# Expert queues dealt by number of blocks in place of expert number, in a mixture-of-experts decoder layer

**Profile.** How to read it: one execution, slowest core, us unless ns; L and a number is a source line. 1 busy time by engine, 2 the same in 40 slices (tenths; PEclk the granted TensorE clock), 3 DMA queues, 4 the chain that set the end, 5 groups by cost and what they waited for, 6 DMA issues and landing times. The chain is left out here.

```text
span 1327.5 us, 19154 instructions
## 1 busy us (share of the span) xinstructions
PE 1185.8 (89%) x5813; PEld 500.1 (38%) x5813; DVE 440.0 (33%) x1094; ACT 214.3 (16%) x437; POOL 136.7 (10%) x155
## 2 busy tenths in 40 slices
PE   3999999888949999799999989998999998999682
PEld 1443444446613444233333333333333333333230
DVE  2112132274402547523232322232323322232265
ACT  1200100453300011111111111111111111111100
POOL 2000000000002001011111111111111111111100
PEclk9999999987979999899999989999999999999986
DMA  9965100471997100689988999899899779786492
GB/s 324 403 257 193 66 2 34 176 218 33 299 293 300 53 20 0 278 317 379 370 310 337 404 417 399 296 397 385 321 395 399 283 291 420 285 313 236 159 427 106
DMA packets 65772, 351.64 MB, mean 265 GB/s; under 512 B 11586, under 2 KB 11586, under 8 KB 32278
## 3 DMA queue, kind: packets, MB, share of 16 engines
q1 hardware_dynamic: 48766, 309.93, 61.2%
q0 software_dynamic: 15680, 37.05, 7.3%
q10 hardware_dynamic: 1240, 3.78, 0.7%
HBM read 336.03 MB, written 34.13 MB: 279 GB/s over the span
## 5 line engine op out<-in xcount | busy, mean ns | idle before, releaser
L1342 PE MATMUL psum<-sb_stream,sb_convg 128*64 128x512 f32 x1664 | 378.0, 608 | 25.0 <-DMA sb_stream<-w_exp_up 22.7
L1342 PEld LDWEIGHTS psum<-sb_stream,sb_convg 128*64 128x64 f32 x1664 | 120.0, 140 | 239.4 <-issue 237.3
L1368 PE MATMUL psum<-sb_stream,sb_hbuf 128*64 128x512 f32 x832 | 190.0, 598 | 0.0
L1478 POOL DMA_INDIRECT expert_rows<-sb_attn,sb_row x52 | 52.2, 1005 | 544.5 <-DVE sb_token L1302 288.5
L1748 DVE TENSOR_TENSOR sb_hbuf<-psum,sb_hbuf 128x256 f32<-128x256 f32 x53 | 22.5, 424 | 232.3 <-ACT sb_hbuf L1535 232.3
L1368 PEld LDWEIGHTS psum<-sb_stream,sb_hbuf 128*64 128x64 f32 x832 | 55.1, 136 | 95.4 <-issue 89.3
L1776 DVE TENSOR_SCALAR sb_attn<-psum,sb_now_gate 128x512 f32<-128x512 f32 x52 | 39.1, 751 | 149.0 <-PE psum L1368 149.0
L614 PE MATMUL psum<-sb_hT,sb_stream 128*128 128x512 f32 x192 | 86.4, 606 | 1.7 <-DMA sb_stream<-w_in 1.7
L678 PE MATMUL psum<-sb_stream,sb_hT 128*128 128x512 f32 x192 | 86.2, 606 | 0.0
L1535 ACT ACTIVATE sb_hbuf<-psum 128x256 f32<-128x256 f32 x53 | 20.3, 383 | 390.7 <-PE psum L1342 389.4
L1316 PEld LDWEIGHTS psum<-sb_cst,sb_work 128*128 128x128 f32 x424 | 51.3, 194 | 43.0 <-issue 43.0
(11 more groups left out here) (307 smaller groups left out, 1040.4 us busy)
## 6 DMA issues: line engine op xcount, KB each, us to landing
sb_stream<-w_exp_gate SPq DMA_DIRECT2D x65, 1024.0 KB
sb_stream<-w_exp_up SPq DMA_DIRECT2D x65, 1024.0 KB
sb_stream<-w_exp_down SPq DMA_DIRECT2D x65, 1024.0 KB, 10.3
sb_stream<-w_ada SPq DMA_DIRECT2D x12, 2048.0 KB, 18.5
sb_stream<-expert_rows SPq DMA_DIRECT2D x7, 2048.0 KB, 19.5
sb_stream<-w_in SPq DMA_DIRECT2D x6, 2048.0 KB, 14.9
sb_stream<-cache_k SPq DMA_DIRECT2D x8, 1024.0 KB, 22.8
sb_stream<-cache_v SPq DMA_DIRECT2D x8, 1024.0 KB, 17.9
```

Of the source, the lines that this page charges most:

```text
L1342: last = pe.matmul(psum[lo:lo + LANE, 0, :].rearrange("p (a n) -> p a n", a=2), xT[:, k, lo:lo + LANE], gu[j][:, k, :, :], start=(k == 0), ...
L1368: last = pe.matmul(psum[lo:lo + LANE, 4 + n, :], hidT[:, k, lo:lo + LANE], dn[j][:, k, n * 512:(n + 1) * 512], start=(k == 0), stop=(k == 1))
L1478: pool.indirect_dma_start(expert_rows, bass.IndirectOffsetOnAxis(ap=row[:, u, :], axis=0), out[:, u, :], None, bounds_check=last_expert_ro ...
```

**Starting point.**

- median of 3 runs: 1329.36 us (1325.12 to 1339.55)
- profiled execution, its own time: 1329.67 us
- its span: 1327.5 us
- mean granted TensorE clock: 0.956
- TensorE busy (PE): 1185.8 us, 89%
- VectorE busy (DVE): 440.0 us, 33%
- gate and up multiplications of the experts (L1342): 378.0 us busy, x1664
- down multiplications of the experts (L1368): 190.0 us busy, x832
- moved by DMA: 351.64 MB, 265 GB/s in the mean

**Computes.**

```python
sizes = jnp.bincount(e_flat, length=N_EXPERTS)          # tokens of each expert
def expert_block(args):
    tb, gb, e = args                                    # tokens, gates, expert
    xb = h[tb]
    hid = jax.nn.silu(xb @ w_exp_gate[e]) * (xb @ w_exp_up[e])   # 1024x256 each
    return (hid @ w_exp_down[e]) * gb[:, None].astype(h.dtype)   # 256x1024
...
routed = jnp.zeros_like(h).at[tok].add(outs.reshape(m_rows, d))
```

**Change tried.** In `queues`, blocks of experts that have two or more blocks (`many`) are numbered first, in the order of their experts, and after them the experts of one block (`few`). Each expert's first block number (`starts`) and the number behind its last (`stops`) come from two running sums in place of one. The expert of a block is looked up as the one whose `starts` and `stops` enclose it, and a number past the last block is replaced by that of the last. The four queues still take a quarter each of the new numbering. The loop, the loads and the buffers stay as they are.

```diff
-                    ends = running(erun[0], erun[1], 96, nblk)[..., 32:]
-                    step(v.tensor_tensor(first, ends, nblk, ALU.subtract))
-                    step(v.tensor_scalar(first, first, float(LANE), 1.0, ALU.mult, ALU.add))
+                    single, few, many, starts, stops = (sel[:, n, :] for n in range(NT))
+                    of_many, total, last_block = (gsum[:, n:n + 1] for n in range(3))
+                    step(v.tensor_scalar(single, nblk, 1.5, None, ALU.is_lt))
+                    step(v.tensor_tensor(few, nblk, single, ALU.mult))
+                    step(v.tensor_tensor(many, nblk, few, ALU.subtract))
+                    ends = running(erun[0], erun[1], 96, many)[..., 32:]
+                    step(v.tensor_tensor(starts, ends, many, ALU.subtract))
+                    step(v.tensor_copy(of_many, ends[:, NE - 1:NE]))
+                    ends = running(erun[0], erun[1], 96, few)[..., 32:]
+                    step(v.tensor_tensor(few, ends, few, ALU.subtract))
+                    step(v.tensor_tensor(total, of_many, ends[:, NE - 1:NE], ALU.add))
+                    step(v.scalar_tensor_tensor(few, few, of_many, single, ALU.add, ALU.mult))
+                    step(v.tensor_tensor(many, starts, single, ALU.mult))
+                    step(v.tensor_tensor(starts, starts, many, ALU.subtract))
+                    step(v.tensor_tensor(starts, starts, few, ALU.add))
+                    step(v.tensor_tensor(stops, starts, nblk, ALU.add))
+                    step(v.tensor_scalar(last_block, total, -1.0, None, ALU.add))
+                    step(v.tensor_scalar(first, starts, float(LANE), 1.0, ALU.mult, ALU.add))
...
-                    step(v.tensor_scalar(cnt[:, 0:TRIPS], cst[:, C_TRIP:C_TRIP + TRIPS], ends[:, NE - 1:NE], None, ALU.is_lt))
+                    step(v.tensor_scalar(cnt[:, 0:TRIPS], cst[:, C_TRIP:C_TRIP + TRIPS], total, None, ALU.is_lt))
...
                     for n in range(2):
                         at = blkf[:, n:n + 1]
                         step(v.tensor_scalar(at, cst[:, C_MOD:C_MOD + 1], tripf, cst[:, C_DIV + n:C_DIV + n + 1], ALU.mult, ALU.add))
-                        step(v.tensor_scalar(cnt, ends, at, None, ALU.is_le))
+                        step(v.tensor_tensor(at, at, last_block, ALU.min))
+                        step(v.tensor_scalar(cnt, stops, at, None, ALU.is_gt))
+                        step(v.scalar_tensor_tensor(cnt, starts, at, cnt, ALU.is_le, ALU.mult))
+                        step(v.tensor_tensor(cnt, cnt, cst[:, C_IOTA:C_IOTA + NE], ALU.mult))
                         step(v.tensor_reduce(at, cnt, AX.X, ALU.add))
-                    step(v.tensor_scalar(blkf, blkf, float(NE - 1), None, ALU.min))
```

**Estimate beforehand.** The prediction took TensorE (640 us unhindered) and DMA (some 580 us) as close limits of the expert loop; 1329 us less 15 for the loop plus 6 for `queues` made 1320, forecast as 1321 us, 1308 to 1340 eight times in ten.

**Outcome.** Run time went down by 1.1%.

| | before | after |
|---|---|---|
| median | 1332.4 us (4 runs) | 1313.92 us (4 runs, 1311.19 to 1316.49) |
| ratio | | 0.9891, 95% interval 0.9849 to 0.9933 |
| profiled execution, span | 1327.5 us | 1313.4 us |
| mean granted clock | 0.956 | 0.961 |
| first to last start of a gate-and-up multiplication | 568.5 to 1232.7: 664.2 us | 571.3 to 1219.1: 647.8 us |

The change made the kernel 1.1% faster, 14.5 us by the ratio. In the two profiled executions the expert loop is 16.4 us shorter. It starts 2.8 us later although the table's stage began 2.5 us earlier (at 521.0 us against 523.5): from the first operation of the table to the loop it takes 50.3 us in place of 45.0. The earlier start is chance: in the eight profiled executions of this document that operation starts anywhere from 520.8 to 531.4 us, whatever the order of the experts.

A forecast was written before the change was run, and what follows sets the result against it.

The forecast's parts named there:

- Two limits close together: Expert loop: TensorE needs 640 us for 52 unhindered steps; DMA needs some 580 us for 240 MB at 414 to 419 GB/s.
- loads that hurt only in bunches: Expert loop: loads fit on average; bunched, they make TensorE wait 22.7 us, and windows together lose about 27 us.
- The loss of the second half: Second half of the expert loop after the change: 8 to 15 us lost, with both queues 2 and 3 always loading last.
- The gain of the loop: Expert loop: about 15 us gained because bunches of loads become rarer.
- The figure of 35 to 40: Routing of the expert loop: estimated number of experts having one block, more than the 26 of queue 3.
- The table: `queues`, before the loop: 24 more dependent VectorE operations at 0.25 us, plus 6 us.
- The sum: Whole kernel: 1329 us, less 15 us for the loop, plus 6 us for `queues`, gives 1320 us.
- its three outcomes: Whole kernel: faster by over 1% 0.33, within 1% 0.50, slower by over 1% 0.17.
- The other side: Last half of the loop falls behind one to two us a trip, pauses lower the clock: 1340 us; no separate chance given.

**Why the prediction held.**

**Main cause.** The kernel is faster because the same 65 loads of expert weights (3.15 MB each) are spread more evenly over the 52 steps of the expert loop, so that TensorE waits 11.5 us for them in place of 22.7 us, and loses less clock behind the waits. With the order alone put back (and the longer computation of the numbering on VectorE kept) the kernel took 1.0041 of the time before; with the change's order it took 0.9891. The order is thus worth 1.5%, 20 us, give or take 7 us by the two intervals. The loops of one profiled execution each differ by less, 659.4 us with the order put back against 647.8 us.

**Two limits close together, and loads that hurt only in bunches.** The prediction had the loop at 640 us without waits for weights, and 27 us lost to them. With all loads after the first left out, the loop took 629.6 us from its first to its last gate-and-up multiplication against 664.2 us before. The mechanism was right and the loss was larger, 34.6 us: 22.7 us of waits and 11.9 us more in which TensorE was busy, at matmuls that ran slower. A step without waits takes 12.2 us (629.6 us for 51 steps and the 7 us of gate-and-up multiplications of the last), where the prediction read 12.3 us off a full window of 221 instructions; full windows have 220 to 232.

**What the new order does.** Forecast were 35 to 40 experts of one block, both last queues loading in every trip of the last 10 to 13, some 2.8 loads a trip there, and almost no loss in the first half. The routing has 38 such experts; both queues load in the last 12 trips, with 32 loads (2.67 a trip); up to 940 us TensorE was busy in 359.7 of 360 us from 580 on, and all five waits come later. The loss of the second half was put at 8 to 15 us; the loop after is 18.2 us longer than that without loads, 3 us more than the upper end. The gain of the loop was put at 15 us: 16.4 us between the two profiled executions, 20 us by the medians. Both losses were taken too small, the one before by more: 27 us for 34.6.

The figure of 35 to 40 had a weaker ground than the prediction gives it. It concluded from 42 us without a gate load, over three steps, that some experts have three blocks or more. By the sequence of loads only two steps lie without a load in that gap, one for each pair of queues, and experts of two blocks do that as well. That nine experts have three blocks or more is so, but the gap doesn't show it; the estimate came out by luck in part.

**The table** (the numbering of the blocks on VectorE). Put at 24 operations of 0.25 us, plus 6 us on the path to the loop. Measured with the order left as it was: 1.0041 (1.0006 to 1.0076), 5.4 us; the trace shows 5 us from the table's first operation to the loop. VectorE's chain was the path there, as read; TensorE gained a wait of 4.0 us for the table. VectorE had some slack all the same: behind the table it waited 2.07 us for TensorE before, and 0.40 us after.

**The sum.** 1329 - 15 + 6 = 1320 us against 1313.9 us, or 14.5 us less than before by the ratio where 9 were forecast. In the profiled executions the span is 14.1 us shorter: 16.4 us by the loop, less 5.3 us by the table, and 3 us by an earlier start of the table's stage and a shorter end, which no run ties to the change. So the sum's two terms were 1.4 and 0.7 us off there, and the rest of the distance to 14.5 us is no larger than what one set of runs of the kernel before differs from another (medians of 1327.9 to 1332.4 us). The forecast time, 1321 us, has the measured one in its range of 1308 to 1340; but of its three outcomes it held "within 1%" the likeliest, with 0.50, and what came, 1.1% faster, lies just inside the one with 0.33.

**The other side.** The fear was that the last half falls behind by one to two us a trip, so that the loop loses as much as before, 1340 us in all. The rate came true: the loop after lost 18.2 us to the loads, nearly all in the last 12 trips, 1.5 us a trip. But the loop before had lost 34.6 us, so this left a gain. A time of 1340 us was measured for another order: experts 9 to 63 first and 0 to 8 last, which has the loads more bunched, took 1340.5 us, 1.0101 of before.

**What did not explain it.** Another order as such: with the experts of odd number last the kernel took 1.0037 of before, no gain. The same experts apart, but first: 0.9961, about half the gain, and 96 instructions fewer than with the change (570 against 666) were done in the loop's first 120 us, where 16 lanes load in ten steps against 13. And experts of one block need not be apart at all: a mere rotation of the old order (53 to 63 first) took 0.9933. Nor is the number of stretches of four steps with seven loads or more the whole measure: the order with nine of them (odd numbers last) waited 24.7 us, that with eight (9 to 63 first) 28.6 us. How much of each is due to which bunch wasn't taken apart.

**What to carry to other kernels.**

Where transfers and arithmetic each nearly fill a loop, count the transfers over every few steps, not over the loop: the order in which equal work is dealt was worth from -1.5% to +0.6% here with the bytes unchanged. Putting the items that never share a load in a queue of their own makes one part of the traffic constant; leave the heaviest stretch for later than the loop's start, where every queue loads anyway (that the start is what makes the difference is argued here, not shown). And price such an order with its table: a chain of 24 small dependent operations ahead of the loop took back 5 us of the 20.

**What the runs showed of the hardware.**

A long wait costs more than its length. In the kernel after, TensorE waits 3.49 us for weights, and the 32 multiplications behind the wait take 8.78 us, where the same 32 took 7.09 us at the loop's start (timeline of TensorE: start us, us busy, count, idle before):

```profile
571.26 7.09 PE L1342 MATMUL psum<-sb_stream,sb_convg 128*64 128x512 f32 x32 [1.50 <-ACT sb_convg L1322]
```

```profile
952.40 8.78 PE L1342 MATMUL psum<-sb_stream,sb_convg 128*64 128x512 f32 x32 [3.49 <-DMA sb_stream<-w_exp_up]
```

Not every wait does this: behind one of 2.58 us in the kernel before, the 32 multiplications took 7.09 us.

```profile
655.64 7.09 PE L1342 MATMUL psum<-sb_stream,sb_convg 128*64 128x512 f32 x32 [2.58 <-DMA sb_stream<-w_exp_up]
```

Against the loop without loads, the kernels before and after lost 11.9 and 6.7 us beside their 22.7 and 11.5 us of waits, half as much again and more. The longest such multiplication took 1112 ns after and 1116 ns before, the median 592 ns; without loads the longest took 643 ns. That is the lower of the clock's two levels (1.2 in place of 2.4 GHz) for a short time, granted after TensorE had stood idle: the granted clock is 0.96 in the window of 940 to 980 us with that wait, and 1.00 from 580 to 940 us, where TensorE was busy. The Trainium skill, "TensorE: Matmul & The Clock Gate", "Part 1: The HAM clock gate", has 1.2 GHz as the state of an idle array; the trace agrees.

DMA moved up to 420 GB/s, mostly weights from HBM to SBUF, in windows of 40 us in which its engines were busy throughout (419 in the window 1100 to 1140 us of the kernel before, 420 in one of the kernel with experts 9 to 63 first). Busy engines don't always give that rate: 398 GB/s in the window 1060 to 1100 us of the kernel after, at a share of 1.01. The Trainium skill, "DMA: Bandwidth & Descriptors", section "Bandwidth", states both a ceiling of the fabric of 435 GB/s and that for transfers between HBM and SBUF the HBM side, about 358 GB/s, binds; the same section gives about 358 GB/s as what each core gets when both cores of an HBM domain stream. Here one core runs the kernel, and its traces stay under the first figure and, in the heaviest windows, well above the second: the measurement decides, 410 to 420 GB/s could be had there.
